# A hybrid decoder step on one core: state-space coefficients computed in the prompt attention, chunk carries multiplied on VectorE and summed by TensorE

## The chip, the core and the metric

The kernel runs on one core of a Trainium2 chip. The metric is the device time of one execution in microseconds (us); lower is better. All arithmetic is in fp32 or in fp32 split into two parts. "PE" is TensorE, "DVE" VectorE, "ACT" ScalarE, "POOL" GpSimd, "SP" SyncE, which only issues DMAs here.

## What is computed

One layer of a hybrid decoder for 256 prompt tokens and 8 sequences with 8 new tokens each (320 token columns in all). The parts that the change touches, cut from the reference:

```python
def s5_mixer(u, h0_re, h0_im, lp):           # 32 groups of 16 channels, 64 complex states each
    dt = jnp.exp(log_dt)[:, None]
    mag = jnp.exp(dt * a_re)
    ab_re, ab_im = mag * jnp.cos(dt * a_im), mag * jnp.sin(dt * a_im)
    den = a_re * a_re + a_im * a_im
    f_re = ((ab_re - 1.0) * a_re + ab_im * a_im) / den
    f_im = (ab_im * a_re - (ab_re - 1.0) * a_im) / den
    bb_re = f_re[..., None] * b_re - f_im[..., None] * b_im
    bb_im = f_re[..., None] * b_im + f_im[..., None] * b_re
    x_re = jnp.einsum('btgc,gnc->btgn', ug, bb_re)          # and x_im with bb_im
    # h[t] = ab * h[t-1] + x[t], complex, over the 256 (or 8) tokens, from h0
    y = einsum(h_re, c_re) - einsum(h_im, c_im) + d * ug
    y = jax.nn.gelu(y)
    y = y * jax.nn.sigmoid(y @ ssm_glu_w + ssm_glu_b)
```

Sample attention has, for each of the 8 sequences, three branches: a window of 512 + new keys, 127 compressed blocks, and the 2048 cached keys of which the blocks chosen by the compressed scores count. The mixture of experts at the end is, per work item of up to 128 tokens of one expert group, `y = sum_e gate_e * (silu(x @ w1_e) * (x @ w3_e)) @ w2_e` over four experts.

## The kernel before

The program is a row of phases, each a block in which every engine has its own instruction list and waits for the others through semaphores; all engines meet between phases. In order: `phase_norm_in`, `phase_project`, `phase_compress`, `phase_prompt_attention`, `phase_sample_attention`, `phase_s5`, `phase_gmlp`, `phase_merge`, `phase_out`, `phase_route`, `phase_moe`. `Chain.link` marks an instruction and makes its engine wait for it, `Chain.mark` only marks it.

**Prompt attention** (L784 to L1010) walks 8 steps (2 token tiles x 4 key heads). For step i DVE first makes the logits and maxima of step i+1 (L942 to L950), then waits for the outputs `pv` of step i and combines them (L965 to L968). ACT does the exponentials (L990, L993) and copies the transposed probabilities out of PSUM. SP's list holds bias and gate rows, then the stores of new K/V rows, an 8 MB copy of the window cache, the K rows of the first sample sequence (L781), and last `load_late_inputs` (L1448 to L1459), the nine state-space inputs and two for the gated MLP.

**Sample attention** (L1065 to L1430) is a loop over the 8 sequences. PE's list in `step(b)` is: the logits against all cached keys of b (L1187), transposes `w0`, `w1` of the window probabilities (L1140), the window's product with V (L1202), the transposes `wk`, `k0` to `k7` of the keys of b+1, the first logits of b+1 (L1161 to L1168), the transposes `p0` to `p4` of the probabilities of b, the transpose `c` of the compressed probabilities of b+1, 16 products with V pages (L1219), and the compressed products of b+1 (L1173 to L1177). All transposes share two PSUM banks; ACT copies the keys out, ACT and DVE the probabilities.

**State space, `phase_s5`** (L1463 to L1803). States lie on partitions, 128 at a time, in 16 tiles i; `H[:, ri, i, :]` is a row of 320 columns for real or imaginary part ri. The steps on the path:
1. ACT exponentials and sine (L1571 to L1575), DVE coefficients `A`, `a2`, `ai2`, `bb` (L1642 to L1679), masked copies `bx` and `cx` of B and C (L1683, L1687). Meanwhile PE transposes u and h0 (L1515, L1519) and POOL sets `BT` to zero (L1627).
2. PE transposes `bx` and `cx` (L1526); DVE copies them: `BT` (L1702, eight pieces of 32 partitions into a zeroed 2x16x128 array) and `CT` (L1704).
3. DVE powers of the coefficients `pw` and jumps `jump` (L1707 to L1735).
4. 32 matmuls of 320 columns make x (L1534: contraction over 128 partitions, 96 of them zeros of `BT`), in four banks, copied into H alternately by DVE (L1740) and ACT (L1579).
5. DVE runs the recurrence over 15 steps, each on the 16 chunks of the prompt at once (L1595 to L1601), POOL meanwhile the 7 steps of the samples.
6. DVE combines the chunk ends into carries (L1756 to L1761).
7. `fix` (L1611 to L1622) adds carry x power to H: per quarter of the states 8 instructions of 128x960. DVE does three quarters, POOL the fourth. A quarter's 8 output matmuls (L1545, 128 rows by 32 columns of weights, 4 column groups) follow it, then `add_input` (L1767), GELU, GLU and the norm.

**Mixture of experts, `phase_moe`** (from L2244). A hardware loop over the work items; each has 48 weight chunks of 1 MB, in a ring of 4 slots. For chunk n ACT rounds to `w_high` (L150), DVE makes `w_low` (L154), PE does 12 matmuls. DVE's list for chunk n begins with the split of chunk n+3. The outputs of the item before are added to the residual during the early chunks: a piece u is given back by two matmuls (L2341, L2342) into bank u%2 of `B` and added by DVE (L2476). `BACK_AT` puts two pieces each at chunks 2 to 7, `PLACES_AT` the next item's placement (L2376, L2466) at chunk 8 and its token numbers (L2328) at chunk 9. The first piece waits for `g_ready`, a small copy by DVE (L2489) at the head of the item, and piece u for the addition of piece u-2.

## Time and profile before

| | us |
|---|---|
| median of 3 runs | 2029.57 |
| lowest and highest of them | 2023.04, 2037.40 |
| the profiled execution | 2022.37 |
| its span in the trace | 2020.7 |
| PE busy in the span | 1639.8 (81%) |
| DVE busy | 1205.8 (60%) |
| ACT busy | 808.1 (40%) |

The profile's page gives busy time by engine, the span in 40 slices of 50.5 us, the chain of work that ended last, and groups of instructions. The trace behind it gives every instruction in order of time with what ended the idle time before it. Phases by the first instruction of each: prompt attention from 534 us, sample attention from 668 us, state space from 948 us, gated MLP from 1134 us, experts from 1351 us. PE's granted clock, in tenths of full speed, averages 5 in three slices of the 40; two of them cover about 1010 to 1111 us, in the state-space phase.

### The profile page before, as it was taken

What the parts mean: (1) busy time and instruction counts of PE and PEld (TensorE: products, weight loads), DVE (VectorE), ACT (ScalarE), POOL (GpSimd) and SP (SyncE); (2) the same over time, 40 slices, a digit from 0 to 9 for tenths busy, and PEclk for the clock granted to TensorE, in tenths of its full rate; (3) what the DMA queues carried; (4) which work ended last, traced back from release to release, by engine and by line L of the source; (5) the groups of instructions that cost most, each with busy time, mean ns of one, the idle gap of its engine ahead of it and who ended that gap; (6) DMA issues with size and microseconds to landing.
All of it is one profiled execution on the core that took longest, in us unless ns stands there. A gap on an engine that the chain in (4) does not pass through costs nothing. (4 is left out here: it accounts for less than half of the span.)

```text
span 2020.7 us, 25909 instructions
## 1 busy us (share of the span) xinstructions
PE 1639.8 (81%) x8192; PEld 1285.0 (64%) x8192; DVE 1205.8 (60%) x1686; ACT 808.1 (40%) x997; POOL 274.9 (14%) x352
## 2 busy tenths in 40 slices
PE   4899999999789788884502489657999999999998
PEld 3799996555677555553301367555786787787785
DVE  4233323653344445545798653465788788788788
ACT  4222223434255323231100432214676676577575
POOL 1000004342200445422234000010000000000000
PEclk9899999999677799997755689858999999999999
DMA  5744459996343668752000274135998898898897
GB/s 163 218 137 132 137 136 183 163 162 99 73 161 100 140 145 181 154 111 59 0 0 3 85 208 166 44 120 179 336 374 281 324 372 300 306 360 318 296 371 257
DMA packets 325410, 371.74 MB, mean 184 GB/s; under 512 B 193845, under 2 KB 227922, under 8 KB 314850
## 3 DMA queue, kind: packets, MB, share of 16 engines
q1 hardware_dynamic: 309650, 327.71, 53.7%
q0 software_dynamic: 14544, 43.01, 9.6%
q8 instruction: 29, 0.48, 0.1%
q10 hardware_dynamic: 1152, 0.26, 0.1%
q14 instruction: 35, 0.29, 0.1%
HBM read 362.84 MB, written 19.47 MB: 189 GB/s over the span
## 5 line engine op out<-in xcount | busy, mean ns | idle before, releaser
L154 DVE TENSOR_TENSOR w_low<-w_raw,w_high 128x2048 fp32r<-128x2048 f32 x212 | 484.6, 2291 | 159.5 <-ACT w_high L150 158.1
L150 ACT CAST w_high<-w_raw 128x2048 fp32r<-128x2048 f32 x212 | 403.8, 1911 | 234.7 <-PE ex_A L161 126.8
L159 PE MATMUL ex_A<-w_high,ex_XT_high 128*128 128x512 f32 x512 | 209.9, 410 | 0.0
L160 PE MATMUL ex_A<-w_low,ex_XT_high 128*128 128x512 f32 x512 | 207.3, 405 | 0.0
L161 PE MATMUL ex_A<-w_high,ex_XT 128*128 128x512 f32 x512 | 207.1, 404 | 0.0
L159 PE MATMUL proj_acc<-w_in_high,hT_high 128*128 128x296 f32 x448 | 135.1, 302 | 14.9 <-DVE w_in_low L154 14.9
L446 POOL DMA_DIRECT2D cmp_pages<-in_cache_kv_cmp x128 | 87.3, 686 | 384.8 <-issue 384.8
L160 PE MATMUL proj_acc<-w_in_low,hT_high 128*128 128x296 f32 x448 | 135.2, 302 | 0.0
L161 PE MATMUL proj_acc<-w_in_high,hT_low 128*128 128x296 f32 x448 | 134.7, 301 | 0.0
L569 PE MATMUL cmp_zps<-cmp_xT,cmp_w1s 128*128 128x512 f32 (+1 forms) x288 | 119.2, 569 | 10.3 <-DVE cmp_xT L623 6.7
L154 DVE TENSOR_TENSOR w_in_low<-w_in_slot,w_in_high 128x1184 fp32r<-128x1184 f32 x56 | 76.5, 1389 | 81.0 <-ACT w_in_high L150 81.0
L161 PEld LDWEIGHTS ex_A<-w_high,ex_XT 128*128 128x128 f32 x512 | 99.3, 194 | 24.3
L159 PEld LDWEIGHTS ex_A<-w_high,ex_XT_high 128*128 128x128 f32 x512 | 99.3, 194 | 23.9
L160 PEld LDWEIGHTS ex_A<-w_low,ex_XT_high 128*128 128x128 f32 x512 | 99.5, 194 | 23.3
L159 PE MATMUL ex_Y<-w_high,ex_hT_high 128*128 128x512 f32 x256 | 102.6, 401 | 0.0
L161 PE MATMUL ex_Y<-w_high,ex_hT 128*128 128x512 f32 x256 | 101.2, 395 | 0.0
L160 PE MATMUL ex_Y<-w_low,ex_hT_high 128*128 128x512 f32 x256 | 101.0, 394 | 0.0
L150 ACT CAST w_in_high<-w_in_slot 128x1184 fp32r<-128x1184 f32 x56 | 64.8, 1182 | 86.7 <-PE proj_acc L341 59.4
L569 PEld LDWEIGHTS cmp_zps<-cmp_xT,cmp_w1s 128*128 128x128 f32 x288 | 52.8, 198 | 68.8 <-issue 53.8
L159 PEld LDWEIGHTS proj_acc<-w_in_high,hT_high 128*128 128x128 f32 x448 | 85.4, 191 | 15.3 <-DVE w_in_low L154 15.3
L1545 PE MATMUL s_yps<-s_H,s_CT 128*32 128x320 f32 x64 | 9.3, 740 | 103.2 <-DVEq L1772 103.2
L161 PEld LDWEIGHTS proj_acc<-w_in_high,hT_low 128*128 128x128 f32 x448 | 85.5, 191 | 0.0
(519 smaller groups left out, 3070.0 us busy)
## 6 DMA issues: line engine op xcount, KB each, us to landing
w_raw<-in_expert_w SPq DMA_DIRECT2D x196, 1024.0 KB, 5.3
w_in_slot<-in_w_in SPq DMA_DIRECT2D x56, 592.0 KB, 5.0
cmp_pages<-in_cache_kv_cmp POOLq DMA_DIRECT2D x128, 128.0 KB, 7.9
cmp_pages<-in_cache_kv_cmp SPq DMA_DIRECT2D x128, 128.0 KB, 6.9
w_raw<-in_w_out SPq DMA_DIRECT2D x16, 1024.0 KB, 6.4
sel_k_rows<-in_cache_kv_sel POOLq DMA_DIRECT2D x64, 128.0 KB, 3.4
sel_k_rows<-in_cache_kv_sel SPq DMA_DIRECT2D x64, 128.0 KB, 3.5
sel_v_rows<-in_cache_kv_sel SPq DMA_DIRECT2D x64, 128.0 KB, 3.8
```

Of the source, the lines that this page charges most:

```text
L150: return copy(high.bitcast(F32R), x)
L154: return dve.tensor_tensor(low.bitcast(F32R), x, high, ALU.subtract)
L159: pe.matmul(out, r(a_high), r(b_high), start=start, stop=False)
L160: pe.matmul(out, r(a_high), r(b_low), start=False, stop=False)
L161: return pe.matmul(out, r(a_low), r(b_high), start=False, stop=stop)
L446: eng.dma_start(view(m.cmp_pages[u][(j % 2) * 64:(j % 2) * 64 + 64, j // 2, r2 * HD:], (P, 8), (1, HD)), page[r2]).then_inc(m.cmp_pages_in ...
L569: mm = pe.matmul(view(zps[:, kv, :], (q.hb, NKV), (16, q.tiles), (1, 16)), m.w1[:, kv, rp, :], mov, start=(rp == 0), stop=(rp == 7))
L1545: mm = pe.matmul(yps[r0:r0 + 32, i // 4, :T], CT[:, ri, i // 4, r0:r0 + 32], H[:, ri, i, :], start=(ri == 0), stop=(ri == 1))
```

## The change

- The coefficients, `bb`, powers and jumps move out of `phase_s5` into prompt attention. DVE's instructions of L1642 to L1656 become `state_arguments` behind step 4, those of L1659 to L1679 `state_inputs` behind step 5 (the scaled B is written over `s5_b`), those of L1707 to L1735 `state_powers` behind step 6; ACT's three activations follow the exponentials of step 5. `load_late_inputs` moves on SP ahead of the stores, the 8 MB copy and the K rows.
- In `phase_s5`, `cx` is made by POOL, its PE transposes come behind the x matmuls, and ACT copies `CT`. `BT` becomes 2x4x128, copied in two pieces, with no zeroing; an x matmul contracts over its 32 partitions alone and takes one of eight banks.
- `fix` goes. Outputs without carries are accumulated by PE behind the recurrence; then for each quarter DVE writes four products of power and carry into `parts` (128x960 each) and PE adds them to the same banks by 16 matmuls of 240 columns. The carries now also cover the last chunk's end, from which the final state is read.
- In sample attention the keys and first logits of b+1 come ahead of the window's product; the V product waits for each piece of probabilities as it comes to it, with `c` inside it.
- In the experts one piece is given back at each of chunks 1 to 9 and 11 to 13, and placement moves to chunk 14 (token numbers to 15).

```diff
@@ phase_prompt_attention, sync, vector, scalar
+            load_late_inputs(sp, m, io)
             for t in range(3):
...
-            load_late_inputs(sp, m, io)
             sp.wait_ge(gate_in, 16 * 3 * NS)
...
                 dve.wait_ge(o_read, i + 1)
+                if i == 4:
+                    state_arguments(dve, v, m, A, dt_exp, v_arg)
+                elif i == 5:
+                    state_inputs(dve, v, m, A, bt, dt_exp, sin_made)
+                elif i == 6:
+                    state_powers(dve, v, m, A, t1)
...
                     exps(i + 1)
+                if i == 4:
+                    state_exponents(act, m, A, dt_exp, v_arg, sin_made)
@@ phase_sample_attention, tensor
+                if more:
+                    turn_keys(b + 1, g)
+                    pe.wait_ge(sel_read, b + 1)
+                    first_logits(b + 1, g)
+
                 arrived(b, wv_in, 2)
...
-                if more:
-                    turn_keys(b + 1, g)
-                    pe.wait_ge(sel_read, b + 1)
-                    first_logits(b + 1, g)
...
-                if more:
-                    pe.wait_ge(pc_ready, b + 2)
-                    turn(g, "c", [(Lc[:], NC_S)])
                 arrived(b, v_in, NPG // 2)
-                g.wait_stored(pe, stored, "p4")
-                g.wait_stored(pe, stored, "p3")
                 for t in range(NPG):
+                    if t % 4 == 0 or t == 15:
+                        g.wait_stored(pe, stored, f"p{(t + 1) // 4}")
+                    if more and t == 12:
+                        pe.wait_ge(pc_ready, b + 2)
+                        turn(g, "c", [(Lc[:], NC_S)])
                     mm = pe.matmul(O[:, :KVW], pT[:, t * P:(t + 1) * P], vrows[:, t, :], start=(t == 0), stop=False)
@@ new, above load_late_inputs
+def state_exponents(act, m, A, dt_exp, v_arg, sin_made):
+    act.wait_ge(m.s5_in, 16 * 9)
+    act.activation(m.s5_ldt[:], m.s5_ldt[:], ACT.Exp).then_inc(dt_exp, 1)
+    act.wait_ge(v_arg, 1)
+    act.activation(A[:, 0, :], A[:, 0, :], ACT.Exp).then_inc(dt_exp, 1)
+    act.wait_ge(v_arg, 2)
+    act.activation(view(A[:, 3, :], (1, 2 * ST)), view(A[:, 1, :], (1, 2 * ST)), ACT.Sin).then_inc(sin_made, 1)
+def state_arguments(dve, v, m, A, dt_exp, v_arg):
+    dve.wait_ge(dt_exp, 1)
...
+def state_inputs(dve, v, m, A, bt, dt_exp, sin_made):
+    dve.wait_ge(dt_exp, 2)
+    dve.wait_ge(sin_made, 1)
...
+def state_powers(dve, v, m, A, t1):
...
@@ phase_s5, tensor
-            pe.wait_ge(stored, 8)
+            pe.wait_ge(stored, 6)
             for j in range(2 * ST):
                 ri, i = divmod(j, ST)
-                if j >= 4:
-                    pe.wait_ge(x_stored[j % 2], j // 2 - 1)
-                pe.matmul(tps[:, j % 4, :T], BT[:, ri, i, :], uT[:, i // 4, :], start=True, stop=True).then_inc(x_made, 1)
+                if j >= 8:
+                    pe.wait_ge(x_stored[j % 2], j // 2 - 3)
+                r = slice(i % 4 * 32, i % 4 * 32 + 32)
+                pe.matmul(x_bank(j)[:, :T], BT[r, ri, i // 4, :], uT[r, i // 4, :], start=True, stop=True).then_inc(x_made, 1)
...
+            pe.wait_ge(ct_stored, 2)
+            pe.wait_ge(recurred, 1)
+            pe.wait_ge(s_done, 1)
+            for q in range(4):
+                for ri in range(2):
+                    for r0 in range(0, P, 32):
+                        pe.matmul(yps[r0:r0 + 32, q, :T], CT[:, ri, q, r0:r0 + 32], H[:, ri, 4 * q + r0 // 32, :], start=(ri == 0), stop=False)
...
+            for q in range(4):
+                pe.wait_ge(parts_made, 4 * (q + 1))
+                for x in range(4):
+                    for r0 in range(0, P, 32):
+                        mm = pe.matmul(view(yps[r0:r0 + 32, q, 1:], (CH, CH), (1, CH - 1)), CT[:, x // 2, q, r0:r0 + 32],
+                                       view(parts[:, q % 2, x, r0 // 32, :], (CH - 1, CH), (1, CH - 1)), start=False, stop=(x == 3))
+                mm.then_inc(y_made, 1)
@@ phase_s5, gpsimd
-            pool.memset(BT[:], 0.0).then_inc(zeroed, 1)
+            pool.wait_ge(in_done, N_IN)
+            for ri in range(2):
+                for par in range(2):
+                    last = pool.tensor_scalar(cx[:, ri, :, par, :], craw[:, ri], m.const("even_group")[:, par:par + 1], (1.0, -1.0)[ri], ALU.mult, ALU.mult)
...
-            pool.wait_ge(carried, 1)
-            fix(pool, c, BT, 3)
@@ phase_s5, vector
+            for x, (p, c) in enumerate(((0, 0), (1, 1), (0, 2), (1, 0))):
+                out = view(parts[:, q % 2, x, 0, :], (CH * (CH - 1), 4), (CH - 1, CH), (1, CH - 1))
+                dve.tensor_tensor(out, power[p], start[c], ALU.mult).then_inc(parts_made, 1)
...
-                s_, n = 1 << k, CH - 1 - (1 << k)
+                s_, n = 1 << k, CH - (1 << k)
...
-            for qi in range(3):
-                fix(dve, v, fx, qi)
-                dve.sem_inc(fixed, 1)
-                if qi:
-                    add_input(qi - 1)
+            for q in range(4):
+                carried_parts(dve, q)
+                if q:
+                    add_input(q - 1)
@@ phase_moe
-BACK_AT = {n: (2 * n - 4, 2 * n - 3) for n in range(2, 8)}
-PLACES_AT = 8
+BACK_AT = {n: u for u, n in enumerate((1, 2, 3, 4, 5, 6, 7, 8, 9, 11, 12, 13))}
+PLACES_AT = 14
...
+                            if u == 10:
+                                pe.wait_ge(h_low, w * NE + 1)
...
                             if f_ == 0:
+                                pe.wait_ge(added, w * 12 + 9)
+                            if f_ == 1:
                                 pe.wait_ge(DT_ready, w + 1)
                                 pe.wait_ge(id_ready, w + 2)
```

## Rows read from the trace of the kernel before

**Rows 1.** The page, chain of work that ended last, by engine.
```profile
PE 26%; ACT 2%; issue 2%; DVE 2%; DMA 0%; DVEq 0%; POOL 0%; ACTq 0%; POOLq 0%
```
**Rows 2.** Timeline of DVE, head of the state-space phase (start, duration, [idle before <-releaser]).
```profile
948.05 3.06 DVE L1645 TENSOR_SCALAR s_small<-s_small 128x16 f32<-128x16 f32 x1
...
957.50 1.14 DVE L1683 TENSOR_SCALAR s_bx<-s_bb,cpack 128x256 f32<-128x256 f32 x4
...
961.68 5.61 DVE L1702 COPY s_BT<-s_tps 32x512 f32<-32x512 f32 x8
...
968.53 0.17 DVE L1707 COPY s_powers<-s_a_re 128x16 f32<-128x16 f32 x1
...
976.33 0.88 DVE L1740 COPY s_H<-s_tps 128x320 f32<-128x320 f32 x2
```
**Rows 3.** Timeline of POOL in the same phase.
```profile
947.57 3.51 POOL L1627 MEMSET s_BT<- 128x4096 f32 x1 [25.80 <-POOLq L2580]
```
**Rows 4.** Timeline of PE; two records a matmul from 976.87 on.
```profile
947.61 2.56 PE L1515 MATMUL s_tps<-cpack,proj 128*128 128x128 f32 x12 [8.47 <-PEq L2580]
...
976.87 17.37 PE L1534 MATMUL s_tps<-s_uT,s_BT 128*128 128x320 f32 x56 [3.56 <-DVE s_H L1740]
...
1102.23 4.52 PE L1545 MATMUL s_yps<-s_H,s_CT 128*32 128x320 f32 x32 [7.49 <-DVEq L1772]
```
**Rows 5.** Windows: stretch, length, PE, PEld, DVE, ACT, POOL busy, PEclk, DMA, GB/s.
```profile
1102.00:1104.50 2.50, 2.27 (x20) 0.97 (x24) 0.66 (x2) 0.47 (x1) 0.00 (x0) 0.50 0.00 0
```
**Rows 6.** Timeline of DVE, carries into outputs.
```profile
1060.64 2.48 DVE L1619 TENSOR_TENSOR s_fix<-s_powers,s_carry 128x960 f32<-128x960 f32 x1 [0.50 <-DVE s_carry L1601]
...
1097.50 1.16 DVE L1619 TENSOR_TENSOR s_fix<-s_powers,s_carry 128x960 f32<-128x960 f32 x1
1098.58 1.15 DVE L1620 TENSOR_TENSOR s_fix<-s_powers,s_carry 128x960 f32<-128x960 f32 x1
...
1106.84 0.55 DVE L1767 SCALAR_TENSOR_TENSOR s_y<-s_uT,feat,s_yps 128x320 f32<-128x320 f32 x1 [1.48 <-PE s_yps L1545]
```
**Rows 7.** Waits, 752 to 783.5 us, one sequence: total, times, longest.
```profile
PE sa_tps L1140 <- ACT sel_logits L1418: 1.5, 1, 1.5
...
PE sa_tps L1140 <- DVE cmp_logits L1302: 1.1, 1, 1.1
...
PE sa_O L1202 <- ACT win_pT L1265: 0.7, 1, 0.7
```
**Rows 8.** Timeline of DVE, the same sequence.
```profile
763.74 0.57 DVE L1281 COPY kc_b<-kc_s 128x254 f32 x1
```
**Rows 9.** Timeline of DVE, prompt attention, behind steps 4, 5 and 6.
```profile
624.04 2.35 DVE L942 SCALAR_TENSOR_TENSOR pa_logits<-pa_S,pa_bias 128x1024 f32<-128x1024 f32 x2 [3.81 <-PE pa_S L871]
...
641.72 2.35 DVE L942 SCALAR_TENSOR_TENSOR pa_logits<-pa_S,pa_bias 128x1024 f32<-128x1024 f32 x2 [3.22 <-PE pa_S L871]
...
665.40 0.69 DVE L965 TENSOR_TENSOR pa_osw<-pa_O,pa_fac 128x512 f32<-128x512 f32 x1 [10.72 <-PE pa_O L909]
```
**Rows 10.** Timeline of SP's queue, prompt attention.
```profile
578.22 45.13 SPq L781 DMA_DIRECT2D sel_k_rows<-in_cache_kv_sel  x8
```
**Rows 11.** Waits, 1537 to 1694 us, one work item of the experts.
```profile
PE ex_B L2341 <- DVE proj L2476: 4.8, 3, 2.0
PE ex_B L2328 <- DVE ex_D L2466: 1.6, 1, 1.6
```
**Rows 12.** Timeline of PE, the same item.
```profile
1534.49 0.39 PE L159 MATMUL ex_A<-w_high,ex_XT_high 128*128 128x512 f32 x1
...
1537.35 0.50 PE L2341 MATMUL ex_B<-ex_y_high,ex_DT 128*128 128x512 f32 x1
...
1545.97 0.63 PE L159 MATMUL ex_A<-w_high,ex_XT_high 128*128 128x512 f32 x1
...
1563.43 0.45 PE L2341 MATMUL ex_B<-ex_y_high,ex_DT 128*64 128x512 f32 x1 [1.19 <-DVE proj L2476]
```
**Rows 13.** Timeline of DVE, the same item.
```profile
1537.14 0.15 DVE L2489 COPY ex_gate<-ex_B 128x4 f32<-128x4 f32 x1
```

More of the change, by code:

```diff
@@ new lines, in state_powers @@
+def state_powers(dve, v, m, A, t1):
+    a2, ai2, pw, jump, jump_i = m.s5_a, m.s5_ai, m.s5_pw, m.s5_jump, m.s5_jump_i
+    tt, ts = dve.tensor_tensor, dve.tensor_scalar
+    v.mark(dve.tensor_copy(pw[:, 0, :, 0], a2[:, 0, :]))
+    v.link(dve.tensor_copy(pw[:, 1, :, 0], ai2[:, 0, :]))
+    w = 1
+    while w < CH:
+        lo = [pw[:, ri, :, :w] for ri in range(2)]
+        top = [view(pw[:, ri, 0, w - 1:w], (CH, ST), (0, w)) for ri in range(2)]
+        tmp = [t1[:, ri, :, :w] for ri in range(2)]
+        new = [pw[:, ri, :, w:2 * w] for ri in range(2)]
+        v.mark(tt(new[0], lo[0], top[0], ALU.mult))
+        v.mark(tt(tmp[0], lo[1], top[1], ALU.mult))
+        v.mark(tt(new[1], lo[0], top[1], ALU.mult))
+        v.link(tt(tmp[1], lo[1], top[0], ALU.mult))
+        v.mark(tt(new[0], new[0], tmp[0], ALU.subtract))
+        v.link(tt(new[1], new[1], tmp[1], ALU.add))
+        w *= 2
+    last = [view(pw[:, ri, 0, CH - 1:], (CH, ST)) for ri in range(2)]
+    for k in range(4):
+        v.mark(dve.tensor_copy(jump[:, k, 0, :], last[0]))
+        v.mark(dve.tensor_copy(jump[:, k, 1, :], last[0]))
+        v.mark(dve.tensor_copy(jump_i[:, k, 0, :], last[1]))
+        v.mark(ts(jump_i[:, k, 1, :], last[1], -1.0, None, ALU.mult))
+        if k < 3:
+            new, tmp = A[:, 14, :], A[:, 15, :]
+            nxt = [A[:, 4 + 2 * (k % 2), :], A[:, 5 + 2 * (k % 2), :]]
+            v.mark(tt(new, last[0], last[0], ALU.mult))
+            v.mark(tt(tmp, last[1], last[1], ALU.mult))
+            v.link(tt(nxt[1], last[0], last[1], ALU.mult))
+            v.mark(tt(nxt[0], new, tmp, ALU.subtract))
+            v.link(ts(nxt[1], nxt[1], 2.0, None, ALU.mult))
+            last = nxt
@@ L1578, in _ @@
                 act.wait_ge(x_made, j + 1)
-                act.copy(H[:, ri, i, :], tps[:, j % 4, :T]).then_inc(x_stored[1], 1)
+                act.copy(H[:, ri, i, :], x_bank(j)[:, :T]).then_inc(x_stored[1], 1)
+            for ri in range(2):
+                act.wait_ge(ct_turned, ri + 1)
+                act.copy(view(CT[:, ri, 0, :], (1, 512)), yps[:, ri, :]).then_inc(ct_stored, 1)
             for k in range(4):
@@ L1626, in _ @@
             c = Chain(pool, pool_step)
-            pool.memset(BT[:], 0.0).then_inc(zeroed, 1)
+            pool.wait_ge(in_done, N_IN)
+            for ri in range(2):
+                for par in range(2):
+                    last = pool.tensor_scalar(cx[:, ri, :, par, :], craw[:, ri], m.const("even_group")[:, par:par + 1], (1.0, -1.0)[ri], ALU.mult, ALU.mult)
+            last.then_inc(cx_ready, 1)
             pool.wait_ge(init, 1)
@@ L1684, in _ @@
             last.then_inc(bx_ready, 1)
-            for ri in range(2):
-                for par in range(2):
-                    last = ts(cx[:, ri, :, par, :], craw[:, ri], m.const("even_group")[:, par:par + 1], (1.0, -1.0)[ri], ALU.mult, ALU.mult)
-            last.then_inc(bx_ready, 1)
-            for n in range(8):
+            for n in range(6):
                 dve.wait_ge(turned, n + 1)
@@ L1696, in _ @@
                     c = dve.tensor_copy(view(h0[:, 0, 0, :], (1, 2 * P)), tps[:, 3, :2 * P])
-                elif n < 6:
-                    if n == 4:
-                        dve.wait_ge(zeroed, 1)
-                    for r in range(4):
-                        rows = slice(r * 32, r * 32 + 32)
-                        c = dve.tensor_copy(view(BT[rows, n % 2, r, :], (4 * P, 4), (1, P)), view(tps[rows, n % 4, :], (P, 4), (1, P)))
                 else:
-                    c = dve.tensor_copy(view(CT[:, n % 2, 0, :], (1, 512)), tps[:, n % 4, :])
+                    c = dve.tensor_copy(view(BT[:, n % 2, 0, :], (1, 512)), yps[:, n % 2, :])
@@ L1768, in add_input @@
                                          op0=ALU.mult, op1=ALU.add).then_inc(y_ready, 1)
[L1770 to L1777 removed]
+            for q in range(4):
+                carried_parts(dve, q)
+                if q:
+                    add_input(q - 1)
+                else:
+                    for n in range(3):
+                        dve.wait_ge(ends_turned, n + 1)
+                        r = 2 * ST if n == 2 else P
+                        dve.tensor_copy(endrow[:r, n, :], tps[:r, n, :P]).then_inc(ends_stored, 1)
             add_input(3)
[L1779 to L1782 removed]
             dve.wait_ge(gelu, 4)
@@ L2365, in _ @@
                         n = 4 * q + c
-                        for u in BACK_AT.get(n, ()):
+                        if n in BACK_AT:
+                            u = BACK_AT[n]
                             if u == 0:
@@ L2493, in _ @@
                     mat, e = order[n // 4]
-                    for u in BACK_AT.get(n, ()):
+                    if n in BACK_AT:
+                        u = BACK_AT[n]
                         dve.wait_ge(back, w * 12 + (u + 1))
@@ L2629, in decoder_step @@
                 late_inputs(nc, m, late)
+                state_memory(nc, m, late)
                 rows = ctx.enter_context(ExitStack())
```

206 lines of the change are left out of this document (77 added, 129 removed).

## The prediction

> **What bounds the kernel now.** I read the chain of work that ended last first: it names PE, but only for 26% of the span [rows 1], since it follows the expert stage and then a hand-over between phases. The table of busy times says the same on average (PE 81%). The change lies mostly elsewhere, so I went through four stages by their timelines and asked in each which wait ends last. In the state-space phase it is not PE. At its head DVE works through coefficients, masked copies, `BT`, `CT` and powers in one list from 948 to 976 us [rows 2]; PE then makes x serially until 994.2 [rows 4]; DVE runs the recurrence, and at its tail the carry products, 8 a quarter [rows 6]. In sample attention PE leads and meets three short waits a sequence [rows 7]. In prompt attention DVE has gaps [rows 9]. In the experts PE is the bound and stands still only where a piece waits for an addition [rows 11].
>
> **Head of the state-space phase.** Before: PE's first transposes start at 947.6, the last x is there at 976.9 + 17.4 + one copy of 0.44 = 994.7 [rows 4, 2], 47 us. Removed from DVE: all between 947.8 and 957.5 (of it 3.06 in one 128x16 operation, which ends as POOL's 3.51 memset ends [rows 2, 3]; that memset goes too), `cx` (as `bx`, 1.14), `BT`'s 5.61, `CT`'s two pieces (as long as two 512-column copies, 1.3), and the powers, 968.5 to 976.3 = 7.8. Added: two 512-column `BT` copies, 1.3. What is left is serial: transposes of u and h0 2.56 + 0.69, of `bx` about 1.9 (8 more at the 0.21 each of the first twelve), the copies of `BT`. DVE's `bx` copies (1.14) and u's copies hide behind the transposes. If POOL's `cx` slows them twofold, as the 128x960 product was slowed from 1.16 to 2.48 beside POOL [rows 6], that is +1.1. So x starts 6.0 us after the phase, near 953.6. `CT` lies beside the x stage.
>
> The x stage itself: 28 matmuls took 17.37, 0.62 each, one after another [rows 4]. The new ones contract over 32 rows, neighbours on different row groups and banks. No row shows that form. The nearest is the output stage, 128 rows by 32 columns on four column groups: 16 matmuls in 4.52, 0.28 each, at a granted clock of 0.50, the lower level of 1.2 GHz [rows 4, 5]. If row groups overlap like column groups, 32 x 0.28 = 9.0, and copies out (16 on each engine at 0.44 to 0.49) are 7 to 8. I take 9.5. Bounds: 8, and with no overlap 32 x 0.62 = 20. New head 6.0 + 9.5 = 15.5: **gain 31** (21 to 32.5).
> The Trainium skill ("TensorE: Matmul & The Clock Gate", section "Measured speedup vs the span model") gives row packing of four 32-row tiles 3.07 times, not 4. By it the x stage would be near 11 at the lower clock and the sum 1.6 smaller; no row here shows row groups.
>
> **Recurrence.** Unchanged, 994.8 to 1050.9.
>
> **Tail.** Before: carries end at 1060.6, the last `add_input` starts at 1106.8 [rows 6], 46.2. A quarter of `fix` was 8 instructions; it becomes 4 products, and PE adds. Alone on DVE their pitch is 1.08 (1097.50 to 1098.58) [rows 6]; POOL no longer works beside them. New: 0.6 for wider carries, 0.5 for ends and the negated copy, 16 x 1.08 = 17.3, three `endrow` copies 0.7, three `add_input` between quarters 3 x 0.5, then the last quarter's 16 matmuls of 240 columns, 4.52 x 240/320 = 3.4, and 0.2 for hand-overs: 24.2. PE's 32 base matmuls (32 x 0.28 = 9.0) lie beside the carries, which take 1050.9 to 1060.6; if they had no cover, a late first quarter would still be taken up before the last. **Gain 22** (19 if the last matmuls wait for those of the quarter before and a product is slowed; 23 at best).
> The trace bears on a rule of the Trainium skill here ("SBUF — State Buffer", section "Who interferes with whom": DVE and GpSimd contend for one exclusive port pair). The product of 2.48 beside POOL against 1.16 alone [rows 6] agrees with it.
>
> **Sample attention.** The three waits are 1.5 (PE for the probabilities behind the last transposed keys), 1.1 (`c`), 0.7 (window product for `w1`) [rows 7]: 3.3 a sequence. Each loses its place: keys and first logits fill the wait for `w1`, the window's product that for the exponentials, V products that for `c`. New: the first logits need `q_blocks` and `kc_b`, ready at 763.74 + 0.57 = 764.3 [rows 8]. PE would be through the keys near 763.9, so it waits some 0.4; behind it in PE's list stands the window's product. `c`'s transposes then sit inside the products. With 0.6 for the hand-overs of the product that is now cut up, 3.3 - 0.4 - 0.6 = 2.3 for each of six sequences, nothing for the first (its pages land late), 0.7 for the last: **gain 14.5**. Bounds: 5 if `q_blocks` binds by a further 1.5 each time (the 1.5 of [rows 7]), 22 if all 3.3 come back in six and the two ends give 2. Neither SP's nor POOL's list changes here, and the transfers have three us a sequence in hand.
>
> **Prompt attention.** DVE's gaps behind steps 4, 5, 6 are 3.81, 3.22 and 10.72 [rows 9]. The moved work costs what it cost: arguments without the memset's block 2.5, inputs (953.3 to 957.5) 4.2, powers 7.8 [rows 2]. The first and last fit; the second is 1.0 too long and delays maxima, exponentials, PE. ACT's exponentials need the inputs, whose eleven DMAs stood behind SP's K rows, issued at 578.22 over 45.13 us [rows 10]; now they go out ahead of those, some 10 us earlier than those rows, so they are there before step 4 ends. What is pushed behind them, stores and K rows, is first needed by sample attention at 668. **Cost 1** (0 to 2; if the inputs landed 5 us late, 5).
>
> **Experts.** Four items. A chunk is 1537.35 - 1534.49 = 2.9 us [rows 12] (12 matmuls). Two pieces a chunk needed the additions of the same chunk, so PE waited 4.8 in three waits, and 1.6 for the placement [rows 11]; with a small one of 0.3 that is 6.7 an item. Behind two of these waits PE ran 5 to 9 matmuls at 0.63 instead of 0.40 (pitch 0.43 against 0.23) [rows 12], about 1.7 each, granted clock down after an idle of 1.6 to 2.0; after 1.19 it did not fall. The new order spreads pieces one a chunk. A chunk's addition comes behind its split in DVE's list, 2.3 and 0.6 after ACT's 1.9: about 4.9 behind the end of the chunk before. The pitch is 2.9 + 0.5 = 3.3 and the piece that needs it is two chunks on, so chunks 2 to 9 don't wait. But three new waits appear. The first piece needs the gate copy, done at 1537.14 + 0.15 [rows 13], and now comes at 1534.5: 2.9 with the semaphore (not in the first item, whose gates lie ready). The turned hidden rows at chunk 10 need the addition of chunk 9 itself, 4.9 - 3.3 = 1.6 to 1.8; the placement at chunk 14 that of chunk 13, 1.8; token numbers at 15 some 0.6. New waits: 4.2 in the first item and 7.1 in each other. The old ones cost 6.7 and the two slow stretches 3.4, 10.1. Without a fall of the clock the gain is 5.9 + 3 x 3.0 = 15; each fall takes 1.7 off, and the waits of 1.8 and 2.9 (2 + 3 x 3 = 11) are as long as the idles that cost clock before. With all 11 it is -4; I take 8: **gain 1** (-5 to +15).
>
> **Sum.** 31 + 22 + 14.5 - 1 + 1 = 67.5. The profiled execution took 2022.4 (span 2020.7): 1954.9. The median of the runs shown is 7.2 above it, so **1962**.
>
> **Rivals.**
> *x without overlap.* For: the form is unseen, and before it matmuls went one at a time. Against: column groups overlap fourfold at the lower clock. x takes 20 instead of 9.5: 1972.
> *The experts lose.* For: 2.9 at chunk 1 is longer than any old wait, and ends in a slow stretch. All 11 falls (5 us more than taken) and one more wait of a us an item: 9 worse, 1971.
> *The experts or the samples gain more.* For: an idle of 1.19 kept the clock, and after 1.8 it may stay too. 14 in the experts, or 7 there and 7 in the samples: 15 better with rounding, 1947.
> *The sample order brings nothing.* `q_blocks` becomes the bound: 14.5 less, 1976.
> *Slower than before.* The additions fall behind PE in the experts: each of twelve pieces waits as the old pairs did, 1.96 + 1.7. That would be 44 an item against 10, 136 in four, 2098. It decides from 17 us an item on (67.5/4), 1.4 a piece. Against: 2.3 + 0.6 on DVE is under the pitch of 3.3.
>
> **How the numbers follow.** The main forecast 0.61; x without overlap 0.10; experts lose 0.10; more gain 0.14; sample order nothing 0.04; slower 0.01. Main case alone: 1952 to 1972 (terms' bounds added as independent). With x's bound of +10.5 and the gains of -15 the range is 1945 to 1978, leaving out under 0.2. What a measurement of this kernel tells from no change is about 1%, 20 us; every case but the last is 46 or more below. Faster 0.97, same 0.02 (several of the losses together), slower 0.01.
>
> **What would show it.** The timeline of PE after the u transposes: x in 8 to 11 us, start near 6 us into the phase; 0.6 a matmul means no overlap. DVE's products at a pitch of 1.08; the last `add_input` 24 us after the carries. One sequence of the samples at 2.3 us less, with a PE wait for `kc_b` or `q_blocks` under 0.6. A new PE wait for `ex_gate` near 2.9 at chunk 1, about 1.8 at chunks 10 and 14, none between, and the granted clock behind each. DVE's gap behind step 5 gone. It is wrong above all if the experts' item, 157 us before, moves by more than 4 us either way, or if PE's base outputs run past the carries.

## The result, and the profile after

| | before | changed |
|---|---|---|
| median of 4 runs, us | 2026.30 | 1926.69 |
| lowest and highest | 2021.97, 2037.40 | 1924.60, 1931.97 |
| the profiled execution's span | 2020.7 | 1925.9 |

The ratio is 0.9504, with a 95% interval of 0.9459 to 0.9550. The direction was forecast, the size was not: 94.8 us went from the span, and 67.5 were forecast. The range began at 1945.

Where the 94.8 us went is read by the start of each stage's first PE instruction in the two timelines:

| stage | before | changed | gain | forecast |
|---|---|---|---|---|
| prompt attention | 128.2 | 130.3 | -2.0 | -1 |
| sample attention | 279.0 | 252.3 | 26.7 | 14.5 |
| state space | 186.3 | 130.4 | 55.9 | 53 |
| gated MLP to routing, fetch of the first item | 238.2 | 238.6 | -0.4 | 0 |
| experts, items 1 to 4 (the last up to the issue of the last store) | 158.7, 157.3, 157.3, 170.7 | 154.2, 154.2, 154.0, 166.3 | 15.2 | 1 |

Two stages hold nearly the whole miss: 12 us of sample attention and 14 of the experts. The state-space phase, which had most of the working, came out 3 us better. The missing 0.6 us lies ahead of prompt attention.

**State space.** The timeline of PE in the changed kernel (two records a matmul):

```profile
928.86 0.82 PE L1645 MATMUL s_tps<-s_uT,s_BT 32*128 32x320 f32 x8 [0.94 <-DVE s_BT L1768]
929.50 0.72 PE L1645 MATMUL s_yps<-s_uT,s_BT 32*128 32x320 f32 x8
...
934.23 1.20 PE L1645 MATMUL s_yps<-s_uT,s_BT 32*128 32x320 f32 x8
...
992.37 6.06 PE L1661 MATMUL s_yps<-s_H,s_CT 128*32 128x320 f32 x64 [55.04 <-DVEq L1790]
...
1021.49 2.16 PE L1672 MATMUL s_yps<-s_parts,s_CT 128*32 128x240 f32 x32 [2.91 <-DVE s_parts L1735]
1024.90 11.22 PE L1680 MATMUL s_yps<-s_yg,s_glu_w 128*128 128x320 f32 x32 [1.25 <-ACT s_yg L1699]
```

and of DVE:

```profile
923.53 1.81 DVE L1757 TENSOR_SCALAR s_bx<-s_b,cpack 128x256 f32<-128x256 f32 x4 [5.87 <-PEq L2620]
...
935.28 0.88 DVE L1774 COPY s_H<-s_yps 128x320 f32<-128x320 f32 x2
...
1002.75 1.16 DVE L1735 TENSOR_TENSOR s_parts<-s_powers,s_carry 128x960 f32<-128x960 f32 x1
1003.83 1.15 DVE L1735 TENSOR_TENSOR s_parts<-s_powers,s_carry_im_neg 128x960 f32<-128x960 f32 x1
...
1023.70 0.55 DVE L1804 SCALAR_TENSOR_TENSOR s_y<-s_uT,feat,s_yps 128x320 f32<-128x320 f32 x1 [1.80 <-PE s_yps L1672]
```

PE starts the x matmuls at 928.9, 5.3 us into the phase, and H is filled at 936.2: a head of 12.6 us against 47 before ([rows 2, 4]) and 15.5 forecast. Products of power and carry have the pitch of 1.08 that [rows 6] showed. The last `add_input` starts at 1023.7, 31.3 after the recurrence, against 56.0 before. `bx` took 1.81 beside POOL's `cx`, not the 1.14 of [rows 2]; it stayed hidden.

**Sample attention.** One sequence of the changed kernel, PE's timeline:

```profile
732.95 0.34 PE L1170 MATMUL sa_X<-qkT,q_blocks 128*64 128x64 f32 x4 [0.40 <-DVE kc_b L1291]
...
740.00 5.35 PE L1229 MATMUL sa_O<-sel_v_rows,sel_pT 128*128 128x256 f32 x24
745.18 0.27 PE L1149 MATMUL sa_tps<-cpack,cmp_logits 128*127 128x128 f32 x1
745.29 1.89 PE L1229 MATMUL sa_O<-sel_v_rows,sel_pT 128*128 128x256 f32 x8
```

The three waits of [rows 7] are gone. The new wait for `kc_b` is 0.40 in this sequence, as forecast, and 0.16 in the five behind it. A sequence now takes 28.13 us. What the prediction had not seen is in the windows of whole sequences of the kernel before (columns as in [rows 5]):

```profile
719.00:752.10 33.10, 27.71 (x145) 18.50 (x145) 17.08 (x55) 10.51 (x21) 15.12 (x21) 0.95 0.70 160
752.10:783.50 31.40, 26.02 (x145) 17.32 (x145) 17.09 (x55) 10.50 (x21) 14.92 (x21) 1.00 0.78 168
```

and of the changed one:

```profile
720.70:749.00 28.30, 25.52 (x145) 17.26 (x145) 17.09 (x55) 10.53 (x21) 15.08 (x21) 1.00 0.79 187
749.00:777.20 28.20, 25.53 (x145) 17.26 (x146) 16.87 (x56) 10.53 (x21) 15.00 (x21) 1.00 0.87 187
```

Before, three sequences of the six in the middle took 33.1 (the granted clock's mean 0.95), three 31.4 (1.00). The rows of the prediction were from one of the 31.4. The timeline of PE in the kernel before shows where the 1.7 us are, the 32 records of products with V behind the wait for `c`:

```profile
741.38 8.83 PE L1219 MATMUL sa_O<-sel_v_rows,sel_pT 128*128 128x256 f32 x32
...
774.48 7.14 PE L1219 MATMUL sa_O<-sel_v_rows,sel_pT 128*128 128x256 f32 x32
```

**Experts.** Waits of PE in one item of the changed kernel (1447 to 1601 us):

```profile
PE ex_B L2375 <- DVE ex_gate L2528: 2.7, 1, 2.7
...
PE ex_B L2413 <- DVE proj L2515: 1.7, 1, 1.7
PE ex_B L2427 <- DVE proj L2515: 1.7, 1, 1.7
```

These are the three large waits that were forecast (2.9, 1.8, 1.8); the small one for the token numbers did not come. The windows of two items of each kernel, before:

```profile
1372.10:1530.80 158.70, 151.95 (x647) 120.39 (x648) 121.50 (x78) 98.07 (x61) 1.17 (x2) 0.97 0.84 304
1530.80:1688.10 157.30, 150.58 (x649) 119.00 (x648) 127.84 (x84) 101.95 (x66) 1.15 (x2) 0.98 0.90 327
```

and changed:

```profile
1446.80:1601.00 154.20, 147.91 (x650) 118.22 (x648) 127.91 (x84) 102.18 (x66) 1.15 (x2) 0.99 0.91 334
1601.00:1754.90 153.90, 147.75 (x648) 118.39 (x647) 127.40 (x84) 102.17 (x66) 1.15 (x2) 0.99 0.92 331
```

PE executes the same matmuls, but is busy 2.7 us less in item 2, mostly because fewer of them run at the lower clock. Call a matmul of 512 columns slow if it took over 0.55 us in the timeline, and a run of them behind a wait a slow stretch. Before there are 23, 17, 16 and 16 slow ones in the four items, changed 20, 7, 7 and 0 (those behind the last chunk of item 4, 8 and 7, left out). At 0.2 us each ([rows 12]: pitch 0.43 and not 0.23) the 38 fewer are 7.6 us. PE's waits between the first and the last chunk of the items fell from 26.9 us in all to 21.9. The other 2.6 of the 15.2 us are in neither, and no run isolates them.

### The profile page after: what moved, and what is told of

The parts are those of the page before. It is cut to its first block and busy times, and to the rows that moved or that the text cites. A ratio compares the mean times of both kernels' runs of the same rounds, so it can differ in the third digit from the quotient of the medians.

```text
span 1925.9 us, 26143 instructions
## 1 busy us (share of the span) xinstructions
PE 1616.4 (84%) x8320; PEld 1274.7 (66%) x8320; DVE 1171.8 (61%) x1667; ACT 811.3 (42%) x1000; POOL 253.0 (13%) x347
## 5 line engine op out<-in xcount | busy, mean ns | idle before, releaser
L154 DVE TENSOR_TENSOR w_low<-w_raw,w_high 128x2048 fp32r<-128x2048 f32 x212 | 484.9, 2291 | 142.5 <-ACT w_high L150 141.4
L159 PE MATMUL ex_A<-w_high,ex_XT_high 128*128 128x512 f32 x512 | 205.1, 401 | 0.0
L569 PE MATMUL cmp_zps<-cmp_xT,cmp_w1s 128*128 128x512 f32 (+1 forms) x288 | 119.2, 569 | 10.3 <-DVE cmp_xT L623 6.7
L159 PEld LDWEIGHTS proj_acc<-w_in_high,hT_high 128*128 128x128 f32 x448 | 85.5, 191 | 15.2 <-DVE w_in_low L154 15.2
L160 PEld LDWEIGHTS proj_acc<-w_in_low,hT_high 128*128 128x128 f32 x448 | 85.6, 191 | 0.0
```

The costliest lines, as they stand in the source:

```text
L154: return dve.tensor_tensor(low.bitcast(F32R), x, high, ALU.subtract)
L159: pe.matmul(out, r(a_high), r(b_high), start=start, stop=False)
L160: pe.matmul(out, r(a_high), r(b_low), start=False, stop=False)
L569: mm = pe.matmul(view(zps[:, kv, :], (q.hb, NKV), (16, q.tiles), (1, 16)), m.w1[:, kv, rp, :], mov, start=(rp == 0), stop=(rp == 7))
```

## The experiments

Theory A: the prediction's waits are right, and what it had wrong is how often the clock falls behind them. Rival B: the waits were mis-sized, or the gain comes from elsewhere. Each experiment keeps everything but the edit shown.

**e1, the experts' new order alone.** The kernel before with the last hunk of the change.

```diff
-BACK_AT = {n: (2 * n - 4, 2 * n - 3) for n in range(2, 8)}
-PLACES_AT = 8
+BACK_AT = {n: u for u, n in enumerate((1, 2, 3, 4, 5, 6, 7, 8, 9, 11, 12, 13))}
+PLACES_AT = 14
...
```

> The kernel before with only the new order of pieces in the experts. Theory A (the prediction's waits are right, its count of clock falls is not): PE waits 2.7 for the gate copy in three items, 1.7 at chunk 10 and 1.7 at chunk 14 in each, as in the changed kernel, and few slow stretches follow; the items go from 157.3 to about 154 and the whole is 13 to 17 us shorter. Theory B (the prediction's own term): as many slow stretches as waits of 1.7 and more, 8 or more, and the whole 0 to 3 us shorter; the 15 us measured in the changed kernel then came with the other edits (another alignment in time).

Ratio 0.9914 (0.9897 to 0.9931), 17 us shorter in the median. In the profile the items take 154.0, 156.3, 153.9 and 166.4, together 13.3 less than before. So most of the 15.2 comes with this edit alone, and theory A holds. Behind the 11 waits of 1.7 to 3.5 us there were four slow stretches, two of them in item 2, where the wait for the gate was 3.5:

```profile
PE ex_B L2341 <- DVE ex_gate L2494: 3.5, 1, 3.5
```

**e2, `c` inside the V products.** The kernel before with one of the two edits of sample attention.

```diff
-                if more:
-                    pe.wait_ge(pc_ready, b + 2)
-                    turn(g, "c", [(Lc[:], NC_S)])
                 arrived(b, v_in, NPG // 2)
-                g.wait_stored(pe, stored, "p4")
-                g.wait_stored(pe, stored, "p3")
                 for t in range(NPG):
+                    if t % 4 == 0 or t == 15:
+                        g.wait_stored(pe, stored, f"p{(t + 1) // 4}")
+                    if more and t == 12:
+                        pe.wait_ge(pc_ready, b + 2)
+                        turn(g, "c", [(Lc[:], NC_S)])
```

> The kernel before with only one edit of the sample attention: the transposes c stand inside the V products and these wait for each piece of probabilities. Theory A: the 1.1 us wait goes in seven sequences (7.7), and with it the three slow stretches of the V products (8.83 instead of 7.14 us, 1.7 each, 5.1): 12.8 us shorter, all sequences alike near 30.3. Rival: the fall of the clock hangs on the 1.45 us wait ahead of the probabilities, which stays: 7.7 shorter, and still sequences with V products of 8.8.

Ratio 0.9918 (0.9892 to 0.9944). The sample attention stage went from 279.0 to 262.8, 16 us shorter: a sequence takes 29.7, 1.67 less than one at full clock before and not 1.10. The windows:

```profile
725.30:755.00 29.70, 25.52 (x145) 17.24 (x145) 17.09 (x55) 10.50 (x21) 15.12 (x21) 1.00 0.77 179
755.00:786.00 31.00, 27.06 (x147) 18.48 (x147) 17.14 (x57) 10.49 (x21) 15.02 (x21) 0.94 0.74 171
```

Of the products with V in the seven sequences that have a wait for `c`, four had run slow before (8.5 us in the first, 8.83 in three); now one does, at its end (7.7 us), and its stretch goes on behind it: the window of 31.0. The edit gave more than the wait of 1.10: PE's busy time per sequence fell from 26.0 to 25.5, with `c`'s transposition now among the products.

**e3, keys first.** The kernel before with the other edit.

```diff
+                if more:
+                    turn_keys(b + 1, g)
+                    pe.wait_ge(sel_read, b + 1)
+                    first_logits(b + 1, g)
                 arrived(b, wv_in, 2)
...
-                if more:
-                    turn_keys(b + 1, g)
-                    pe.wait_ge(sel_read, b + 1)
-                    first_logits(b + 1, g)
```

> The kernel before with only the other edit of the sample attention: keys and first logits of the next sequence ahead of the window's product. The waits of 1.45 and 0.67 go, one of 0.4 comes: 1.7 in seven sequences, 12 us shorter. Theory A: the 1.1 us wait for c is still there and brings the three slow stretches of the V products, so 12 and no more. Rival: the slow stretches came from both waits together and go: 17 us shorter.

Ratio 0.9970 (0.9952 to 0.9989): the stage is 272.0, 7 us shorter and not 12. A full-clock sequence takes 29.8, 1.6 less, as worked out. But the first sequence lost 2.7 (38.5 against 35.8), because PE came earlier to the K rows and waited 4.4 for their DMA instead of 1.7, and the slow stretches stayed, in four of seven products with V, behind waits for `c` of 1.1 (1.38 in one sequence):

```profile
788.20:818.00 29.80, 26.02 (x145) 17.32 (x145) 16.85 (x56) 10.54 (x21) 14.97 (x21) 1.00 0.76 177
818.00:849.50 31.50, 27.72 (x147) 18.52 (x147) 16.82 (x57) 10.54 (x21) 14.97 (x21) 0.95 0.70 168
```

So the two edits are worth 1.6 and 1.67 a sequence alone and 3.24 together, and the slow stretches go with the wait for `c`, not with the one of 1.45, which e2 kept and e3 removed: the rival named for e3 falls, and the one for e2.

**e4, x matmuls with neighbours in the same row group.** The changed kernel; in the three loops over x (PE, DVE, ACT):

```diff
                 ri, i = divmod(j, ST)
+                i = i % 4 * 4 + i // 4
```

> The changed kernel with the x matmuls in another order: four neighbours in turn read the same 32 rows instead of four different row groups. If row groups overlap, as the 0.20 us a matmul suggests, the stage becomes serial: 32 x 0.53 = 17 us instead of 7, 10 us longer. If the gain came only from having eight banks and shorter weights, it stays near 7.

One run, of 1946.1 us, so only its profile is read. The state-space phase took 141.4 instead of 130.4, 11.0 longer. The windows of the x stage in e4:

```profile
936.40:938.00 1.60, 1.54 (x7) 1.21 (x9) 0.50 (x2) 0.16 (x1) 0.00 (x0) 1.00 0.00 0
938.00:945.00 7.00, 7.00 (x29) 5.59 (x27) 2.95 (x6) 2.52 (x7) 0.00 (x0) 0.53 0.00 0
```

and in the changed kernel:

```profile
928.80:936.20 7.40, 6.54 (x64) 4.31 (x64) 6.47 (x18) 6.19 (x16) 0.00 (x0) 1.00 0.00 0
```

Same matmuls, same banks, only the order differs: from the first x matmul to the last copy into H 19.4 us against 7.3. The overlap of row groups is shown, its price over the whole stage is not, since the clock differs too (1.00 in the changed kernel; in e4 0.53, most of the time 1.2 GHz). At the same level, the first 1.6 us of e4 did 3.5 matmuls, about 0.45 each, against 0.23 in the changed kernel. There the copies out (DVE and ACT busy 6.5 and 6.2 of 7.4 us) are the bound and not PE: while its banks were still free, four matmuls took 0.64 us (928.86 to 929.50), 0.16 each. The rival, eight banks and shorter weights alone, falls: e4 has both.

**e5, piece 0 no longer waits for the gates.** The changed kernel; the gates stand in bank 1, and piece 0 uses bank 0.

```diff
                             if u == 0:
                                 pe.wait_ge(y_low, w * 4 + 4)
+                            if u == 1:
                                 pe.wait_ge(g_ready, w + 1)
```

> The changed kernel, where only piece 1 (bank 1, in which the gates stand) waits for the gate copy, not piece 0 (bank 0). Theory A (a wait of 2.7 at chunk 1 in items 2 to 4 is paid in full, and slow stretches only sometimes follow): the wait shrinks to about 0.3 (for the last low half of y, ready some 0.2 us after the chunk before), 3 x 2.4 = 7 us shorter than the changed kernel, give or take one slow stretch of 1.7. Rival: DVE and the ring of weights are late by as much, and PE waits the same time two or three chunks on: no gain.

Ratio to before 0.9482 (0.9438 to 0.9527), which does not tell the whole kernel from the changed one; its profile had 7 us more in prompt attention, where the code is the same. Items 151.2, 150.6, 150.4: 3.0, 3.6 and 3.6 less than in the changed kernel, 11 us with the last. The wait fell from 2.69 to 0.27 or 0.50, and those at chunks 10 and 14 did not grow, so the rival falls. In the first three items there is no slow matmul left, and their windows have a clock of 1.00. About half of the gain is waits, the other half clock, where 7 us were expected from the waits. The half that is clock can't be put down to the edit: e4, whose experts are those of the changed kernel, has no slow matmul in items 1, 2 and 4 either.

**e6, the other two waits by banks.** As e5, and:

```diff
-                            pe.wait_ge(added, w * 12 + 12)
+                            pe.wait_ge(added, w * 12 + 11)
...
                             if f_ == 0:
-                                pe.wait_ge(added, w * 12 + 9)
+                                pe.wait_ge(added, w * 12 + 8)
...
-                                mm = pe.transpose(B[:, f_ % 2, f * P:(f + 1) * P], hid[:, f * P:(f + 1) * P], I)
+                                mm = pe.transpose(B[:, TURN_BANK[f_], f * P:(f + 1) * P], hid[:, f * P:(f + 1) * P], I)
...
-                            if u == 10:
+                            if u == 9:
                                 pe.wait_ge(h_low, w * NE + 1)
```

with `TURN_BANK = (1, 1, 0, 1)`.

> The kernel of e5 with the two other waits taken away by banks: the turned hidden rows at chunk 10 go to bank 1, so they need piece 7 and not piece 8; the placement at chunk 14 waits for piece 10 (its own bank) and not 11. Theory A: 2 x 1.73 x 4 = 14 us more, 21 shorter than the changed kernel, items near 148. Rival: PE runs into the splits of weights (ACT 1.9 and DVE 2.3 a chunk, and what else these do), half of it comes back as waits for w_low.

Ratio to before 0.9496 (0.9471 to 0.9522): no gain over e5, though both waits are gone from their places. They had moved one chunk on:

```profile
PE ex_B L2363 <- DVE ex_D L2507: 2.1, 1, 2.1
PE ex_B L2376 <- DVE ex_hT L154: 1.7, 1, 1.7
PE ex_B L2376 <- DVE ex_y L154: 0.3, 1, 0.3
```

The piece at chunk 11 now waits for DVE to read the turned rows out of the same bank (1.7), the token numbers at chunk 15 for the placement (2.1). The items take 153.0, 153.4 and 153.4, 2 to 3 us more than in e5 with as much waiting; the difference is slow matmuls, 12 to 14 an item. Theory A for this kernel falls, and its rival in part: what is late next was not a weight split.

**e7, products added as they come.** The changed kernel:

```diff
-                pe.wait_ge(parts_made, 4 * (q + 1))
                 for x in range(4):
+                    pe.wait_ge(parts_made, 4 * q + x + 1)
```

> The changed kernel, where PE adds each product of power and carry as soon as it is there (four matmuls) instead of all four of a quarter. The last quarter's tail shrinks from 3.4 us of matmuls behind the last product to 0.9: 2.5 us shorter, the other quarters hidden behind DVE. Rival: PE's shorter pauses keep its clock up, and the GLU's matmuls take 8.9 instead of 11.2: 5 shorter.

The phase took 128.4 instead of 130.4, but the gain of 2.0 us is not shown to be the edit's. The last `add_input` starts 99.1 us into the phase and not 100.2, 1.1 earlier where 2.5 were expected; the rest is the GLU, at 10.3 and not 11.2. And the other kernels have the phase both ways. Without the edit it took 130.4 and 130.2 (changed, e11) and 127.8, 127.8 and 127.7 (e5, e6, e10), where the last `add_input` starts at 99.9 and the GLU's 32 matmuls take 8.85, as in e5:

```profile
1032.81 8.85 PE L1680 MATMUL s_yps<-s_yg,s_glu_w 128*128 128x320 f32 x32 [1.26 <-ACT s_yg L1699]
```

With the edit it took 128.4, 128.8 and 129.0 (e7, e8, e9), the GLU 10.3, 11.7 and 11.7. So the edit is worth some 0.8 to 1.1 us up to the last `add_input`, and the GLU's clock, which differs between kernels with the same code there, hides it. The rival, a GLU of 8.9 with the edit, is not borne out. The whole kernel's ratio, 0.9518 (0.9492 to 0.9545), does not tell it from the changed one.

**e8, e6 and e7 together.**

> e6 and e7 together. Theory A: the gains add up, 21 + 2.5 = 23 to 24 us shorter than the changed kernel, near 1903.

Ratio to before 0.9486 (0.9439 to 0.9532). Since e6 had moved its waits, the 23 us did not come. But e8 shows the clock apart from the waits. Its experts are word for word those of e6, and PE's waits in the second item are the same three (2.1, 1.7, 0.3). The windows of items 2 and 3 in e6:

```profile
1447.20:1600.60 153.40, 149.36 (x650) 119.62 (x648) 127.60 (x84) 102.06 (x66) 1.15 (x2) 0.98 0.93 335
1600.60:1753.90 153.30, 149.26 (x648) 119.54 (x647) 127.53 (x84) 102.07 (x66) 1.15 (x2) 0.98 0.93 335
```

and in e8:

```profile
1453.20:1603.50 150.30, 146.26 (x648) 117.24 (x647) 127.57 (x84) 102.11 (x66) 1.16 (x2) 1.00 0.95 342
1603.50:1753.90 150.40, 146.36 (x649) 117.16 (x648) 127.63 (x84) 102.08 (x66) 1.16 (x2) 1.00 0.94 342
```

3 us an item, all of it in PE's busy time: in these two items e6 has 13 and 14 slow matmuls behind the 2.1 us wait, e8 none. In items 1 and 4 both have some behind it (12 and 6 in e6, 8 and 8 in e8). A wait of a given length at a given place does or does not cost clock.

**e9 and e10, the moved waits taken away too.** The changed kernel with its pieces on other banks. Pieces alternate banks by chunk, so that those at chunks 9 and 11 both use bank 1 and the turned rows bank 0; the gates stand in bank 0; token numbers one chunk later. The waits for `added` and the gates are set to match, as in e5 and e6. e9 has e7's edit, e10 has not.

```diff
+BANK = {u: n % 2 for n, u in BACK_AT.items()}
...
-                    mm = pe.matmul(B[:, 1, :NE], Dm[:ROWS[t], t, :], m.gate4[:ROWS[t], t, :], start=(t == 0), stop=(t == 2))
+                    mm = pe.matmul(B[:, 0, :NE], Dm[:ROWS[t], t, :], m.gate4[:ROWS[t], t, :], start=(t == 0), stop=(t == 2))
...
-                                pe.wait_ge(added, w * 12 + (u - 1))
-                            give_back(u, B[:, u % 2, :]).then_inc(back, 1)
+                                pe.wait_ge(added, w * 12 + (9 if u == 9 else u - 1))
+                            give_back(u, B[:, BANK[u], :]).then_inc(back, 1)
...
-                        if n == PLACES_AT + 1:
+                        if n == PLACES_AT + 2:
```

> The kernel of e8 in which the two waits that had moved are taken away too: pieces alternate banks by chunk (chunks 9 and 11 use bank 1, the turned rows at chunk 10 bank 0), the gates stand in bank 0, and the token numbers come at chunk 16 instead of 15. Theory A (an item is 146.6 us of work plus its waits plus 0.2 us for each slow matmul, as e5, e6 and e8 add up): the waits of 1.7 and 2.1 go, an item takes 147 instead of 150.4, and none is long enough for a slow stretch: 14 to 17 us shorter than e8, near 1908. Rival: the late work of DVE at chunk 10 and 14 shows as a wait for a weight split instead: 150.

> As e9, but with the changed kernel's own wait for a quarter's products in the state-space tail. It should be 2 us longer than e9, with the same items of 147 us.

Ratios to before 0.9386 (0.9353 to 0.9419) and 0.9385 (0.9353 to 0.9416), medians 1906.0 and 1903.8, against 1908 expected of e9. PE's waits in one item of e10 (the first fence), and the windows of three:

```profile
PE ex_B L2376 <- DVE ex_y L154: 0.3, 1, 0.3
```

```profile
1289.60:1435.90 146.30, 145.88 (x649) 117.39 (x649) 121.16 (x78) 98.34 (x61) 1.16 (x2) 1.00 0.92 328
1435.90:1581.90 146.00, 145.69 (x648) 117.36 (x647) 127.63 (x84) 102.24 (x66) 1.15 (x2) 1.00 0.98 351
1581.90:1728.00 146.10, 145.83 (x648) 117.25 (x647) 126.80 (x84) 102.14 (x66) 1.16 (x2) 1.00 0.97 350
```

PE is busy 145.8 of 146.1 us at full clock: inside an item there is no wait of note left for the order of the pieces to remove (the 2.1 and 2.2 behind the last chunk of item 4 stay). The rival, a wait for a weight split, falls. The 2 us expected between e9 and e10 are not there: the state-space phase took 129.0 with e7's edit and 127.7 without.

**e11, the changed kernel again beside them.**

> The changed kernel again beside them. Theory A: items of 150.1 to 154.2 us, of 146.6 and waits of 3.5 or 6.2 and 0 to 2 slow stretches an item, whose number differs from run to run of one kernel. Rival: the slow stretches fall at the same places as in the first profile (items 1, 2 and 3).

Median 1936.7, ratio to before 0.9533 (0.9501 to 0.9565), so e9 and e10 are some 30 us, 1.6%, under the changed kernel of the same occasion. Its items take 154.0, 154.1, 153.9 with 19, 6 and 7 slow matmuls, behind the same waits as in the first profile (chunk 14 in items 1 and 3, chunk 1 in item 2; item 1 has a further stretch at its head in both). Here the rival holds: in the same kernel the slow stretches came back at the same places. Two more kernels have the same experts' code and other code ahead of it, and there they did not: e4 has 0, 0, 21 and 0 slow matmuls in its items (151.0, 152.9, 157.8 us for the first three), e7 has 17, 22, 6 and 7 (154.0, 156.7, 154.1), behind the same waits.

The first three items of every kernel add up from the waits, 0.2 for each slow matmul, and a remainder of 145.8 to 148.3 us. Before, item 2: 147.2 + 6.7 + 17 x 0.2 = 157.3; changed, item 2: 146.6 + 6.2 + 7 x 0.2 = 154.2; e5, item 3: 146.7 + 3.7 = 150.4. The remainder is not constant, so the sum says nothing of effects under some 2 us.

## Why the prediction was wrong, step by step

**Sample attention, 14.5 forecast, 26.7 measured: the step that failed is "3.3 - 0.4 - 0.6 = 2.3 for each of six sequences".** Two terms. First, 0.6 was taken off "for the hand-overs of the product that is now cut up", a cost that no row showed; e2 showed that this edit gives more than its wait, 1.67 instead of 1.10. The 0.4 for `kc_b` was right once and 0.16 in the other five. The six came out at 3.24 (31.37 to 28.13), 5.6 us more in all. Second, all was read from one sequence that ran at full clock. Three of the other six before were 1.7 longer, in the V products behind the wait for `c` [rows 7], 5.2 us that no term held. The windows of all sequences would have shown it ahead of the result. The ends gave the remaining 1.4. The 26.7 lie above the step's own bound of 22.

**Experts, 1 forecast, 15.2 measured: the step that failed is "With all 11 it is -4; I take 8".** The three waits and their places were forecast well: 3.5 in item 1 and 6.2 in the others, against 4.2 and 7.1, in all 3.6 us less. That eight of eleven such waits bring a slow stretch was wrong. The eleven, of 1.7 to 2.7 us, brought three; with the same experts' code e11 has three, e7 five and e4 two, and e1 has four. The prediction's "Without a fall of the clock the gain is 5.9 + 3 x 3.0 = 15" met the 15.2, but partly by luck, since the three stretches that came were made up for by smaller waits and by the 2.6 us that no run isolates. The reasoning "as long as the idles that cost clock before" took the length of the wait for the cause. The trace of the kernel before already spoke against it. In each of its four items the wait of 1.7 for the second pair of pieces has no slow matmul behind it, while the shorter one of 1.6 for the token numbers has:

```profile
1554.40 0.50 PE L2341 MATMUL ex_B<-ex_y_high,ex_DT 128*128 128x512 f32 x1 [1.70 <-DVE proj L2476]
1554.74 0.39 PE L2342 MATMUL ex_B<-ex_y,ex_DT 128*128 128x512 f32 x1
...
1573.02 0.92 PE L2328 MATMUL ex_B<-cpack,ex_D 128*128 128x1 f32 x6 [1.63 <-DVE ex_D L2466]
...
1575.32 0.63 PE L161 MATMUL ex_A<-w_high,ex_XT 128*128 128x512 f32 x1
```

And e6 beside e8 shows that length and place together do not decide. The rival "the experts or the samples gain more" had the mechanism, but its price of 15 allowed for one of the two and both came, 26.

**State space, 53 forecast, 55.9 measured: right, with terms off both ways.** Head, 31 forecast, 34.5 measured, above its bound of 32.5: x in 7.3 us and not 9.5, because the column groups of [rows 4, 5], at 0.50 of the clock, were the nearest row, while the new stage ran at 1.00 and was bound by its copies; PE started 0.7 us earlier. (The terms given for that start add up to 6.45 and not 6.0; it was 5.3.) Overlap of row groups was right (e4); since the copies were the bound, how far it goes does not show in the time. Tail, 22 forecast, 24.6 measured up to the last `add_input`: 31.3 after the recurrence against 33.9 (24.2 + 9.7), since the last quarter's matmuls took 2.16 and not 3.4. Against that the GLU took 11.2 and not 8.9, and the transposes behind it 4.6 and not 3.8, at a lower granted clock (0.79 for the GLU's matmuls, 0.99 before): 3.2 lost that no term held. The GLU's part of it is not the edit's alone, as the 8.85 of e5, e6 and e10 shows. `bx` beside POOL was slowed 1.6 times, hidden as said.

**Prompt attention, -1 forecast, -2.0 measured.** DVE's gaps were filled as forecast (that of 3.22 behind step 5 is gone, that of 3.81 is 0.98). The cost can't be told: this stage took 128 to 137 us in four kernels that share the old code of it and 129 to 139 in nine that share the new one.

**The range.** Its lower end took in one gain of 15 and not two. Both were put into one case of 0.14. The clock is part of both misses: 5.2 of 12.2 us in the samples, 7.6 of 14.2 in the experts. The rest is terms that were mis-sized.

## What to carry to other kernels

Read a repeated stage by the windows of all its repetitions before pricing it from one: a mean granted clock of 0.95 beside 1.00 is worth 1.7 us in 31, and an edit that removes the pause ahead of the slow stretch can take that too. Look in every repetition which waits have a slow stretch behind them and which have none. Price waits and slow stretches as two separate terms, the first from the order of the lists, the second as a range from none to all. When a wait is taken away through banks, look at once at who reads the new bank and what stands one place further in the list: two waits of 1.7 came back as 1.7 and 2.1 until both lists were shifted. Compare a small gain in one phase with all kernels that share its code: 2.0 us in e7 lay inside what the clock did to the others.

## What the runs showed of the hardware

The granted clock fell behind some waits of 1.1 to 3.5 us and not behind others of the same length at the same place in the same code: in items 2 and 3 of e6 13 and 14 slow matmuls, in those of e8 none; over four kernels with the same experts' code 34, 32, 52 and 21 slow matmuls in four items (changed, e11, e7, e4). But in the same kernel it fell at the same places on another occasion (the changed kernel and e11, one profile each). What aligns it is not settled here.

The Trainium skill ("TensorE: Matmul & The Clock Gate", Part 1) says that the number of slow matmuls at a kernel's start varies from run to run. The traces agree: in the first 80 us 30 matmuls of the input projection took over 0.4 us in the changed kernel and 37 in e11, the same code.

A matmul of 32 rows by 320 columns in fp32 cost PE 0.23 us with neighbours on other row groups, bound by the copies behind it (0.16 while the banks were free), and about 0.45 with neighbours on the same rows, all at full clock. The 128-row form took 0.62 ([rows 4]) at a mean clock of 0.88.

Prompt attention took 130.3 us in the changed kernel and 139.0 in e8, whose code is the same there. The difference is PE's busy time, at another mean granted clock (0.72 and 0.65):

```profile
541.00:671.30 130.30, 114.92 (x577) 99.52 (x578) 66.22 (x205) 58.78 (x229) 4.69 (x7) 0.72 0.39 116
```

```profile
541.40:680.40 139.00, 124.99 (x576) 108.88 (x576) 66.19 (x204) 58.93 (x229) 4.71 (x7) 0.65 0.36 109
```

So up to 9 us between two of these kernels are not of their edits' making, as much as several of the gains read above, and stages have to be compared by themselves.
